# A streaming encoder step: regrouping the state-space blocks between weight slabs, and a weight split moved behind the states

## The edit

PE: `table` is cut in two. `turned_table(m+1)` (the four transposes) stays in the middle of slab b. `local_kernel(m+1)` goes behind slab c, and `outputs(m)` too, so that one block of small tiles follows slab c: outputs of this step, local kernel and inputs of the next. `tab_ps` now counts two for a step. ACT: `xt_copy` is cut in two as well; `toep_copy` and its store go to the start of a step, behind `trig` and `y_copy`. `y_copy` and `toep_copy` now wait for `v_read`, which DVE raises after L1795. `turned_loads` goes ahead of B', `products` behind slab b. DVE: `split_l` of A' goes from between the scans and the states to behind the states. POOL and SP: the counts of their waits on `tab_ps` follow; nothing in their order changes.

```diff
@@ SP @@
-                        sp.wait_ge(tab_ps, 8)
+                        sp.wait_ge(tab_ps, 16)
@@ POOL, in_table @@
-                pool.wait_ge(tab_ps, m)
+                if m:
+                    pool.wait_ge(tab_ps, 2 * m - 1)
@@ ACT @@
             def xt_copy(m):
-                act.wait_ge(tab_ps, m + 1)
+                act.wait_ge(tab_ps, 2 * m + 1)
                 s_.activation(xt[:]...).then_inc(xtab_cp, 1)
+            def toep_copy(m):
+                act.wait_ge(tab_ps, 2 * m + 2)
+                act.wait_ge(v_read, m + 1)
                 if m >= 2:
                     act.wait_ge(t_stored, 16 * (m - 1))
                 s_.activation(toep[m % 2][:], ...).then_inc(toep_cp, 1)
             def y_copy(m):
                 act.wait_ge(y_ps, m + 1)
+                act.wait_ge(v_read, min(m + 2, 8))
             def ssm_step(m):
+                trig(m + 1)
+                if m:
+                    y_copy(m - 1)
+                toep_copy(m)
+                store_toep(m)
                 for i, t in enumerate(SSM_SLABS[m]):
-                    if i == 1 and m:
-                        y_copy(m - 1)
+                    if i == 1:
+                        turned_loads(m)
                     split_h(t + AHEAD, t + AHEAD)
                     if i == 1:
+                        xt_copy(m + 1)
                         if m < 6:
                             whole_turns(m + 2)
-                            products(m + 2)
-                        xt_copy(m + 1)
                     z_out(t)
                     if i == 0:
                         xm_copy(m + 1)
-                    if i == 1:
-                        turned_loads(m)
-                        store_toep(m + 1)
-                if m < 6:
-                    trig(m + 2)
+                    if i == 1 and m < 6:
+                        products(m + 2)
+            y_copy(6)
+            toep_copy(7)
+            store_toep(7)
             split_h(a35 + AHEAD, a35 + AHEAD)
             z_out(a35)
-            y_copy(6)
@@ DVE @@
             def scan_and_turn(m):
-                t0 = SSM_SLABS[m][0] + AHEAD
-                split_l(t0, t0)
             def ssm_step(m):
                 turn_in(m)
                 scan_and_turn(m)
+                split_l(t0, t0)
                 split_l(t0 + 1, t0 + 1)
@@ PE @@
-            def table(m):
+            def turned_table(m):
...
+                last.then_inc(tab_ps, 1)
+            def local_kernel(m):
+                if m:
+                    pe.wait_ge(toep_cp, m)
+                pe.wait_ge(xtab_cp, m + 1)
...
             def inputs(m):
-                pe.wait_ge(toep_cp, m + 1)
             def outputs(m):
-                pe.wait_ge(v_read, m + 2)
+                pe.wait_ge(xtab_cp, m + 2)
             def ssm_step(m):
                 z_slab(a, a)
-                if m:
-                    outputs(m - 1)
-                z_slab(b, b, middle=(5, lambda: table(m + 1)))
+                z_slab(b, b, middle=(5, lambda: turned_table(m + 1)))
                 z_slab(c, c)
+                outputs(m)
+                local_kernel(m + 1)
                 inputs(m + 1)
             def first_turns():
+                pe.wait_ge(toep_cp, 8)
             z_slab(SSM_SLABS[7][0], SSM_SLABS[7][0])
-            outputs(6)
```

More of the change, by code:

```diff
@@ L1179, in _ @@
                     xt_copy(0)
-                    store_toep(0)
-            trig(1)
             for m in range(7):
@@ L2462, in table @@
                     for jj in range(2):
-                        tr(sp_[:, 2 * c + jj, 0:P], xd[:, c, jj].rearrange("p b s k -> p (b s k)"), ident[:])
+                        last = tr(sp_[:, 2 * c + jj, 0:P], xd[:, c, jj].rearrange("p b s k -> p (b s k)"), ident[:])
+                last.then_inc(tab_ps, 1)
[3 more added lines that the diff above has]
+                pe.wait_ge(xtab_cp, m + 1)
                 for j in range(PB):
@@ L2542, in _ @@
             z_slab(9, 1)
-            table(0)
+            turned_table(0)
             z_slab(10, 2)
             z_slab(11, 3)
+            local_kernel(0)
             inputs(0)
```

## What the kernel has to compute

```
z = h @ w_in                                   # 1024 x 4608: u, q, k, v, two gates
u, q, k, v, g_s, g_a = split(z)
# state-space branch, 64 groups of 16 channels, 64 complex states per group
bu = einsum('blgk,gpk->blgp', u, bbar)         # inputs of the states
s  = scan over time: s[t] = abar * s[t-1] + bu[t]
y  = Re(einsum('blgp,gkp->blgk', s, c)) + d * u
```

## Baseline

| what | value |
|---|---|
| median of three runs | 1146.6 us (1146.35 to 1147.81) |
| the profiled execution's own time | 1148.82 us |
| its span | 1147.0 us |
| PE busy | 1131.1 us (99%) |
| DVE busy | 721.8 us (63%) |
| ACT busy | 568.6 us (50%) |
| POOL busy | 247.6 us (22%) |
| steps 0 to 7 of the state-space branch | about 105.6 to 290 us of the span |

### Profiler output for the unedited kernel

One profiled execution on the slowest core, in us unless ns is written; L12 is line 12 of the kernel. 1 busy time (PEld: TensorE's weight loads), 2 busy tenths in 40 slices (PEclk: granted clock), 3 DMA queues, 4 the chain that ended last, 5 costly groups with the idle time before them and its releaser, 6 DMA issues.

```text
span 1147.0 us, 20105 instructions
## 1 busy us (share of the span) xinstructions
PE 1131.1 (99%) x8136; PEld 1042.6 (91%) x8136; DVE 721.8 (63%) x1186; ACT 568.6 (50%) x1073; POOL 247.6 (22%) x211
## 2 busy tenths in 40 slices
PE   8999999999999999999999999999999999999997
PEld 8999999999779999998889988889889889989986
DVE  6454999997684644554773452574859438636845
ACT  6564756762797533343664242454327415614642
POOL 1066788871110000000000000000044015013203
PEclk9899999999999999999999999999999999999999
DMA  9443345445202632444556103215332323242152
GB/s 218 131 122 94 97 109 167 131 137 167 71 2 74 196 124 87 128 162 123 166 163 205 66 27 112 72 40 181 93 86 80 111 73 79 88 129 61 56 178 83
DMA packets 154141, 128.75 MB, mean 112 GB/s; under 512 B 15713, under 2 KB 127265, under 8 KB 153729
## 3 DMA queue, kind: packets, MB, share of 16 engines
q1 hardware_dynamic: 142560, 114.76, 33.8%
q10 hardware_dynamic: 11488, 12.70, 3.3%
HBM read 110.73 MB, written 16.84 MB: 111 GB/s over the span
## 4 chain that ended last, share of the span: by engine, by line
PE 93%; ACT 3%; DVE 2%; issue 1%; DMA 1%; DVEq 0%; SPq 0%; ACTq 0%
PE gp L2363 33%; PE gp L2756 14%; PE sp L2756 13%; PE gp L3069 6%; PE sp L3069 6%; PE gp L2833 4%; PE gp L2660 3%; PE gp L3022 2%; PE sp L2988 1%; PE sp L2660 1%; ACT sc L1221 1%; PE gp L2389 1%; PE sp L2860 1%; PE sp L2499 1%; PE sp L2487 1%
## 5 line engine op out<-in xcount | busy, mean ns | idle before, releaser
L1629 DVE TENSOR_TENSOR wL<-wraw,wH 128x1024 fp32r<-128x1024 f32 x140 | 179.2, 1281 | 170.3 <-ACT wH L953 168.3
L953 ACT ACTIVATE wH<-wraw 128x1024 fp32r<-128x1024 f32 x140 | 147.5, 1055 | 224.6 <-PE sp L2756 50.0
L2363 PE MATMUL gp<-aH,wH 128*128 128x288 f32 (+2 forms) x800 | 175.9, 302 | 0.0
L2363 PE MATMUL gp<-aL,wH 128*128 128x288 f32 (+2 forms) x800 | 172.3, 297 | 0.0
L2363 PE MATMUL gp<-aH,wL 128*128 128x288 f32 (+2 forms) x800 | 172.2, 297 | 0.0
L900 POOL TENSOR_TENSOR comb<-wraw 128x512 f32<-128x512 f32 x12 | 16.1, 1342 | 648.9 <-DMA wraw<-in_w_ff 581.9
L2363 PEld LDWEIGHTS gp<-aH,wH 128*128 128x128 f32 x800 | 130.3, 190 | 4.2 <-issue 3.0
L2363 PEld LDWEIGHTS gp<-aL,wH 128*128 128x128 f32 x800 | 130.7, 190 | 0.0
L2363 PEld LDWEIGHTS gp<-aH,wL 128*128 128x128 f32 x800 | 130.7, 190 | 0.0
L2756 PE MATMUL gp<-wH,fH 128*128 128x512 f32 x208 | 81.2, 390 | 0.0
L2756 PE MATMUL gp<-wL,fH 128*128 128x512 f32 x208 | 80.9, 389 | 0.0
(11 more groups left out here) (530 smaller groups left out, 2819.6 us busy)
## 6 DMA issues: line engine op xcount, KB each, us to landing
wraw<-in_w_ff SPq DMA_DIRECT2D x64, 512.0 KB, 4.2
wraw<-in_w_in SPq DMA_DIRECT2D x36, 512.0 KB, 4.1
gates_scratch<-sq ACTq DMA_DIRECT2D x16, 288.0 KB, 2.5
gate<-gates_scratch SPq DMA_DIRECT2D x16, 288.0 KB, 4.1
wraw<-in_p_att SPq DMA_DIRECT2D x8, 512.0 KB, 4.7
wraw<-in_w_glu SPq DMA_DIRECT2D x8, 512.0 KB, 3.9
wraw<-in_p_ssm SPq DMA_DIRECT2D x8, 512.0 KB, 3.8
wraw<-in_w_out SPq DMA_DIRECT2D x8, 512.0 KB, 4.0
```

What stands on the lines that cost most here:

```text
L953: s_.activation(wH[s][:], wraw[w][:], ACT.Copy).then_inc(wh_done, 1)
L1629: v.tensor_tensor(wL[s][:], wraw[w][:], wH[s][:], ALU.subtract).then_inc(wl_done, 1)
L2363: last = mm(gp[:, b + h, 0:n], w[:, k, :], y[:, k, c0:c0 + n], start=(k == 0 and w is wH[s] and y is xh), stop=(k == KT - 1 and w is wL[s]))
```

## Timing with the edit

Change in run time: +1.1%.

The changed kernel takes 1160.3 us (median of 5; 1158.1 to 1161.9) against 1146.6: a ratio of 1.011, interval 1.010 to 1.012. It is slower by 13.7 us between the medians. The five runs of the kernel before lay in two groups, 1146.4 to 1146.6 and 1147.8, and in the experiments its median was 1147.9, so the loss is 12 to 14 us. The prediction said 1158, between 1147 and 1170. The profiled execution's span grew from 1147.0 to 1160.0.

The account below looks back on a forecast made before the run. PE, busy 99% of the span, was taken as the bound. D(7) 12.9 us later, less 1.7 in step 7, made 11.2 on 1148.8: 1160.0; that execution lay 2.2 above the median, so 1158, range 1147 to 1170.

Parts of the forecast that it names:

- The split of A' holds the next step's inputs through SP's queue: SP's small DMAs for `u2` queue behind the load of C', which waits for that split; cover before the change 4.0 us.
- The length of the loop: Steps 1 to 6: S + 7.8 = 25.1 us each, against 22.85 for PE alone and 23.39 before.
- S: Time from DVE's first instruction in a step to the end of the split of A': 11.65 us before, 17.3 taken after.
- the sign that I gave: PE idles 2 to 3 us ahead of `inputs` in steps 1 to 6, released by a DMA of `u`.
- The split beside GpSimd: On DVE, the split takes 1.22 us alone and 2.28 beside `e_table`, by an exclusive lock on the shared port pair.
- The second path, through the load of C': C' loaded, rounded and split before DVE's next `turn_in`: S + 6.9, hidden in steps 1 to 6, deciding in step 0.
- The clock: Rival, 5%: PE's clock falls to 1.2 GHz for 3.3 us behind each of six waits, 20 us more, 1178.
- D(1): End of `inputs(1)` on PE, 127.15 us before the change.
- D(7): End of `inputs(7)` on PE: 280.35 us forecast against 267.48 before, 12.9 more.
- D(0): End of `inputs(0)` on PE, 105.56 us before the change.
- What I cost at nothing: Waits for `v_read`, moved stores, loads and tables, and SP's wait for `tab_ps`, all taken as covered: 0 us.
- The savings of the block: Fewer tile-switch gaps on PE: 0.54 us less a step, or 0.2 by the skill's drain rule; swallowed by PE's wait.

Follow-up runs that it names:

- the run with fillers: The changed kernel with 14 small filler matmuls on PE between the local kernel and the inputs of steps 1, 3 and 5: 1157.5 us, 1.0091.
- half-way: The changed kernel with the split of A' behind the third of the states' six large instructions, not behind them all: 1145.9 us, 0.9986.

## Looking back

### Why the prediction was right, point by point

*The split of A' holds the next step's inputs through SP's queue: right.* The split alone makes the loss (1.0108), and without it there is none (0.9983).

*The length of the loop: right in the mean, wrong in its form.* Predicted was S + 7.8 with one S of 17.3, 25.1 us for each step and a wait of 2.3 in each. Measured are 25.6 in the mean, from waits of 4.2, 2.5 and 4.2 us in three steps and none in the three between. So the sign that I gave, a wait of 2 to 3 us in each step, did not come. I had let `in_table` meet the states in every step and had not asked what PE's own wait does to POOL. The ends that I took from rows, 13.1 and 19.0, were both nearly reached: S was 13.2 to 14.6 in the even steps, 17.6 to 19.0 in the odd ones. The tail behind S was a little longer too: from SP's first small DMA to `inputs` it took 6.3 to 6.7 us, not 6.0, since the eight issues took 4.7 to 5.1 us and not 3.9, and in step 5 the last landed in 3.1 and not 2.5.

*The split beside GpSimd: borne out.* The lock named in the prediction stands in the Trainium skill, "SBUF — State Buffer", under the heading "SBUF: two separate sides". The changed kernel's trace agrees: its scan took 2.59 us beside `e_table` of 1.43 and 1.36 without it.

*Step 6: misread.* I wrote that steps 0 to 6 have `in_table` beside the states, with 16.9 us and more, and gave step 6 the same loop as the others. The last `in_table` is in step 5, and the kernel before shows a fourth row of the kind that bounded S, 15.8 us from DVE's first instruction in step 6 to the end of the states, which I did not use:

```profile
245.63 0.74 DVE L1792 TENSOR_TENSOR rot<-sp,er 128x576 f32<-128x576 f32 x1
...
261.23 0.18 DVE L1824 COPY hs<-init 128x8 f32<-128x8 f32 x1
```

*The second path, through the load of C': right, and nearly as long as it was said to be.* It was seen alone once the inputs' DMAs were out of the way: S + 6.4 and not S + 6.9, and a ratio of 1.0053. But in step 0, where I had it decide, it hardly did: the split of C' ended with `inputs` (128.8), 1.1 us sooner than summed.

*The clock: I gave it 5%, and it fell in every wait.* I priced it at 20 us; it was 4.7 by the trace, since the long waits are three and not six, and each cost 1.5 to 1.6 us and not 3.3. The sum that gave 1158 has no such term: of the 25.6 us a step, 0.8 is the clock.

*Where the sum went: near the mark in part by luck.* D(1) came at 128.8 (128.6 predicted), D(7) at 282.6 (280.4), step 7 gained 1.8 (1.7). So the term that was too small is the six steps: 15.1 us of delay at D(7) against 12.9. Without the clock's 4.7 it would have been 10.4, and the run with fillers, whose clock stays at 1.00, has 10.3 (172.2 us from D(0) to D(7), against 161.9 before). So my loop with the same S in each step was too long by some 0.4 us a step, and the clock, which I had left out of the sum, added 0.8. The two errors have opposite signs and cancel in part.

*What I cost at nothing: no wait of PE came of it, but one item was wrong.* SP did get to its wait for `tab_ps` before `local_kernel(7)` was done (281.4), and its DMA behind it went out at 281.5. PE had no wait from it: step 7 gained what was summed.

*The savings of the block: smaller than summed.* PE's weight loads in steps 1 and 2, changed kernel (idle before in brackets; before: the earlier trace rows):

```profile
148.48 0.94 PEld L2512 LDWEIGHTS sp<-hs,zm 64*64 64x64 f32 x32 [0.17 <-issue]
...
150.11 0.16 PEld L2480 LDWEIGHTS sp<-zm,xm 128*32 128x32 f32 x8 [0.20 <-issue]
...
179.14 0.17 PEld L2487 LDWEIGHTS sp<-zm,xm 128*32 128x32 f32 x8
179.40 0.94 PEld L2500 LDWEIGHTS sp<-u,xt 64*64 64x64 f32 x32
```

There is a gap of 0.20 from 64 x 64 to 128 x 32 tiles. On the way back, wherever nothing is waited for, the view marks none; 0.09 us lie between the rows. By the rule of the Trainium skill ("TensorEngine Tiling (Array Packing)", Key Properties), that a change of the tiling mode drains TensorE, there should have been two; the trace agrees for one direction and shows no marked gap for the other. By the marked gaps the step saves 0.34 us then, not the 0.54 that I had taken from my count nor the 0.2 by the rule; the steps without a wait in the version with the split put back take 23.0 us against 23.4, 0.4 less. Six times 0.34 are 2.0 us; step 0 costs 1.4 and step 7 gains 1.8, and PE waits 1.1 for the states: 1.3 us remain. Behind D(0) the traces have just that, 1.4 us less (1144.1 - 104.0 against 1147.0 - 105.6). The medians say 2.0. D(0) itself lies between 102.8 and 105.7 us in the traces of the eleven kernels, which do the same work up to it, so what is above 1.4 can't be put down to the block.

### What to carry to other kernels

An engine that is never the bottleneck can hold the key to a queue. The instruction that frees a buffer decides when the next load is issued, and in a queue that runs in order it decides for every DMA behind that load too: before such an instruction is moved, list what stands behind the load and how much earlier than its use it lands (here 4.0 us; the delay of 1.6 to 2.9 in the quick steps cost nothing, and that of 6.0 to 7.3 in the slow ones made PE wait). And a delay that is bounded from two rows need not lie between them in each turn of a loop: the loop can go back and forth between both ends, here, as I read the traces, because a wait lets the other engines catch up.

### What the runs showed of the hardware that was not expected

- Waits of TensorE of 4.2, 2.5 and 4.2 us were followed by a granted clock of 0.50 to 0.58 for two to four microseconds, at 1.5 to 1.6 us each. With the split alone moved, waits of 3.0, 2.2 and 2.6 us were followed by 0.50 to 0.60 as well, and with the inputs' DMAs ahead one of 1.9 us by 0.55 to 0.60. Waits of 1.4 and 1.5 us (input tables left out), of 1.6 (half-way) and of 1.6 and 1.8 (inputs' DMAs ahead) left the granted clock at 1.00 in the windows around them. With small matmuls in the wait it stayed at 1.00.
- The scan of 128 x 576 took 1.36 us alone and 2.59 beside GpSimd's `e_table` of 1.43, while VectorE's instructions in the steps that read PSUM (L1800 to L1803) took 0.75 with GpSimd beside them and without.
- Going from 64 x 64 tiles to 128 x 32 left TensorE's weight loads idle for 0.20 us; going back, the view marks no idle time (0.09 us between the rows).
